# A two-layer decoder trunk: the order of turns, copies and subtractions in its mixers

## The edit

In the second mixer's first two groups (g = 0 and 1) each turn stands one piece later. At the last piece before the output projection of the second mixer (behind the last piece of `uq7`) a head's `probs` step comes before `rows`. At the first piece of the output projection VectorE takes the other steps, among them turn 37, before `scores`. At the first piece of `k2` in the first mixer `probs` comes before the weight split. The set of instructions stays the same.

```diff
         if g < 7:
-            at(b[1] + 1, ("turn", k))
-            at(b[1] + 2, ("turn", q))
-            at(b[1] + 3, ("turn", ropes))
+            first = 2 if g < 2 else 1
+            at(b[1] + first, ("turn", k))
+            at(b[1] + first + 1, ("turn", q))
+            at(b[1] + first + 2, ("turn", ropes))
...
-    plan[AT1["o0"] - 1].sort(key=lambda step: ("turn", "rows", "probs", "split").index(step[0]))
+    plan[AT1["o0"] - 1].sort(key=lambda step: ("turn", "probs", "rows", "split").index(step[0]))
...
             plan.setdefault(n, []).insert(0, ("split", 0))
+    plan[AT0["k2"]].sort(key=lambda step: ("probs", "split").index(step[0]))
     return plan
...
                             ins.then_inc(x_added, 1)
-                        for what, arg in steps_after(n):
+                        steps = steps_after(n)
+                        if n == AT1["o0"]:
+                            steps = sorted(steps, key=lambda step: step[0] == "scores")
+                        for what, arg in steps:
                             if what == "split":
```

## The computation

```python
def mla_mixer(h, positions, w_down, q_a_g, kv_a_g, w_uq, w_ukv, q_g, k_g, w_o):
    down = h @ w_down
    c_q, c_kv, k_pe = jnp.split(down, [Q_LORA_RANK, Q_LORA_RANK + KV_LORA_RANK], axis=-1)
    c_q, c_kv = rmsnorm(c_q, q_a_g), rmsnorm(c_kv, kv_a_g)
    q = to_heads(c_q @ w_uq, N_MLA_HEADS)
    kv = to_heads(c_kv @ w_ukv, N_MLA_HEADS)
    k_nope, v = kv[..., :QK_NOPE_DIM], kv[..., QK_NOPE_DIM:]
    ...
    q, k = rmsnorm(q, q_g), rmsnorm(k, k_g)
    ...                          # rotary positions on the last 64 of q and k
    o = causal_softmax_attention(q, k, v)
    return o @ w_o

def reference(x, ...):
    for layer in range(DEPTH):
        h = rmsnorm(x, ln_mix_g[layer])
        x = x + (sb_fox_mixer(h, ...) if layer % 2 == 0 else mla_mixer(h, ...))
        h = rmsnorm(x, ln_mlp_g[layer])
        x = x + jnp.square(jax.nn.relu(h @ w_up)) @ w_down
    return x
```

## The kernel as it stood

| what | value |
|---|---|
| time, median of 3 runs | 2089.99 us (2089.73 to 2090.76) |
| the profiled execution, its own time | 2089.66 us |
| its span in the trace | 2087.9 us |
| TensorE matmuls, busy | 2074.0 us, 99% |
| VectorE busy | 1381.6 us, 66% |
| ScalarE busy | 1058.0 us, 51% |
| GpSimd busy | 85.7 us, 4% |
| mean granted TensorE clock | 1.000 |
| chain that ended last | TensorE 98%, VectorE 1%, ScalarE 1% |

### Its profile

How to read it: one execution, slowest core, us unless ns; L and a number is a source line. 1 busy time by engine, 2 the same in 40 slices (tenths; PEclk the granted TensorE clock), 3 DMA queues, 4 the chain that set the end, 5 groups by cost and what they waited for, 6 DMA issues and landing times.

```text
span 2087.9 us, 25717 instructions
## 1 busy us (share of the span) xinstructions
PE 2074.0 (99%) x10422; PEld 1757.4 (84%) x10422; DVE 1381.6 (66%) x1765; ACT 1058.0 (51%) x1508; POOL 85.7 (4%) x133
## 2 busy tenths in 40 slices
PE   8999999999999999999999999999999999999999
PEld 7887888888888888888888898888888888888887
DVE  6545455566866866785555687556785786686677
ACT  6545565444544544454445676444544454454453
POOL 0000000000000000000000255000000000000000
PEclk9999999999999999999999999999999999999999
DMA  8544454655556565565655533455565556556554
GB/s 284 176 148 162 162 162 145 196 174 192 203 184 198 183 218 182 181 222 182 197 186 171 157 125 123 161 182 182 181 222 182 201 199 188 198 181 206 178 181 162
DMA packets 198478, 381.96 MB, mean 183 GB/s; under 512 B 10892, under 2 KB 17112, under 8 KB 198360
## 3 DMA queue, kind: packets, MB, share of 16 engines
q1 hardware_dynamic: 198312, 380.29, 55.8%
q10 hardware_dynamic: 48, 0.02, 0.0%
HBM read 378.19 MB, written 2.10 MB: 182 GB/s over the span
## 4 chain that ended last, share of the span: by engine, by line
PE 98%; DVE 1%; ACT 1%; DMA 0%; issue 0%; POOL 0%; SPq 0%; DVEq 0%; ACTq 0%; POOLq 0%
PE psum L1503 23%; PE psum L1434 15%; PE psum L1436 15%; PE psum L1435 15%; PE psum L1506 11%; PE psum L1724 5%; PE psum L1725 5%; PE psum L1723 5%; PE psum L1567 1%; PE psum L1653 1%; PE psum L1521 1%; DVE halves L987 0%; PE psum L1630 0%; PE psum L1476 0%; PE psum L1654 0%; PE psum L1614 0%
## 5 line engine op out<-in xcount | busy, mean ns | idle before, releaser
L987 DVE TENSOR_TENSOR halves<-raw,halves 128x1024 fp32r<-128x1024 f32 (+1 forms) x724 | 865.2, 1203 | 526.7 <-ACT halves L700 520.7
L700 ACT CAST halves<-raw 128x1024 fp32r<-128x1024 f32 (+1 forms) x724 | 736.1, 1026 | 720.4 <-PE psum L1436 381.1
L1503 PE MATMUL psum<-h,halves 128*128 128x512 f32 x2048 | 639.0, 395 | 0.0
L1506 PEld LDWEIGHTS psum<-h,halves 128*128 128x128 f32 x2048 | 380.1, 188 | 87.6
L1506 PE MATMUL psum<-h,halves 128*128 128x256 f32 x2048 | 397.9, 278 | 0.0
L1434 PE MATMUL psum<-halves,a 128*128 128x512 f32 x892 | 351.2, 394 | 0.0
L1436 PE MATMUL psum<-halves,a 128*128 128x512 f32 x892 | 347.6, 390 | 0.0
L1435 PE MATMUL psum<-halves,a 128*128 128x512 f32 x892 | 347.2, 389 | 0.0
L1503 PEld LDWEIGHTS psum<-h,halves 128*128 128x128 f32 x2048 | 314.3, 189 | 2.8
L1434 PE MATMUL psum<-halves,h 128*128 128x512 f32 (+1 forms) x508 | 201.8, 397 | 0.0
L1436 PEld LDWEIGHTS psum<-halves,a 128*128 128x128 f32 x892 | 167.4, 188 | 35.4
(11 more groups left out here) (231 smaller groups left out, 1667.0 us busy)
## 6 DMA issues: line engine op xcount, KB each, us to landing
raw<-in_mlp_w_up SPq DMA_DIRECT2D x128, 1024.0 KB, 5.2
raw<-in_mlp_w_down SPq DMA_DIRECT2D x128, 1024.0 KB, 5.2
raw<-in_sf_w_in SPq DMA_DIRECT2D x45, 1024.0 KB, 5.0
raw<-in_sf_w_o SPq DMA_DIRECT2D x16, 1024.0 KB, 5.1
raw<-in_mla_w_o SPq DMA_DIRECT2D x16, 1024.0 KB, 5.1
raw<-in_mla_w_down SPq DMA_DIRECT2D x8, 1024.0 KB, 5.0
raw<-in_mla_w_ukv SPq DMA_DIRECT2D x8, 1024.0 KB, 5.4
raw<-in_mla_w_uq SPq DMA_DIRECT2D x8, 768.0 KB, 4.6
```

The costliest lines, as they stand in the source:

```text
L700: nc.scalar.copy(half_piece(n, 0), raw_piece(n)).then_inc(hi_done, 1)
L987: v.tensor_tensor(half_piece(n, 1), raw_piece(n), half_piece(n, 0).bitcast(F32), ALU.subtract)\
L1503: last = mm(bank, half_piece(n, 0)[:, cols], src[:, k].rearrange("p s t -> p (s t)"), start=(k == 0), stop=(k == KT - 1))
L1506: last = mm(bank[:, T:2 * T], half_piece(n, 1)[:, cols], src[:, k, 0], start=False, stop=False)
```

## A guess before measuring

TensorE, busy in 99% of the span, was taken to set the time, with only its short mixer gaps to win. The terms 0.9 + 1.0 + 0.3 = 2.2 us gave 2087.9 us, range 2086.2 to 2089.8.

## Timing with the edit

The edit hardly moved the run time (+0.49%).

The kernel with the change took 2100.6 us (median of 5 runs, 2099.69 to 2102.18) beside 2090.28 us (5 runs, 2089.73 to 2090.95) for the kernel before: a ratio of 1.0049, with a 95% interval of 1.0038 to 1.0061. It became 10.3 us slower. In the profiled executions the span went from 2087.9 to 2098.1 us, 10.2 us more, with the same 25717 instructions. The mean granted TensorE clock went from 1.000 to 0.998.

The account below looks back on a forecast made before the run.

Parts of the forecast that it names:

- TensorE's gaps are all there is to win: Both mixers: the TensorE waits that the change aims at add up to 4.3 us, 0.2% of 2089.99 us.
- The first mixer, 0.9 us: Step k2: head's subtraction ahead of a 1.22 us weight subtraction brings ScalarE's exponential earlier; whole 0.9 us wait counted.
- The first two groups, a gain of 1.0 us: Second mixer: k_tok waits, 1.2 us, go; one of two 0.8 us eviction waits may; 1.0 of 2.0 us counted.
- Before the output projection, a gain of 0.3 us: Probabilities' copy before queries' eviction saves 0.7 us, early turn 37 a 0.8 us wait, k_tok later; 0.3 us net.
- The way to the other side: Second mixer's first groups: scores and next turns wait longer for VectorE, late k_tok adds its wait; near 2091 us.

## Looking back

### Why the prediction was wrong

It said 2087.9 us, 0.1% faster; the kernel took 2100.6 us, 0.5% slower.

The main cause: in the second mixer the rotary turn (the transposition of a group's rotary parts) of each of the first two groups was moved behind ScalarE's eviction of the next group's queries, and that eviction waits for this very turn, because all groups share one query buffer. The same move put VectorE's copies of the turned rotary keys, which the scores need, behind the next group's statistics, which wait for ScalarE. At the first of the two places ScalarE idled 4.07 us for the turn, VectorE 3.79 us for ScalarE, and TensorE 4.91 us for VectorE's copies; at the second place TensorE idled 3.92 us for them. Behind these waits its clock was at the lower level (0.50), which by an estimate from the clock's rows cost 4.0 us more. With only the two rotary turns moved, and nothing else of the change, the kernel took 2102.3 us beside 2090.1. With the whole change and a second query buffer it took 2089.5 us, and with the whole change but the rotary turns at their old place, ahead of the eviction and the statistics, 2090.9 us.

- That only order changes, and that TensorE's gaps are all there is to win (4.3 us): no run contradicts it as a bound on the gain. It was no bound on the loss, since order alone can make new gaps.
- The first mixer, 0.9 us from the head's subtraction in front of the weight split: right. There the head's subtraction started at 193.66 us instead of 194.79 and the wait of 0.9 us is gone; the last such subtraction of the mixer, in an order that did not change, started at 229.1 us instead of 230.2. The time that this step alone is worth was not measured.
- The first two groups, a gain of 1.0 us: this step failed. It looked at the waits of the moved turns (for `k_tok`, the keys that GpSimd scales, and for VectorE's reads) and not at who waits for a turn elsewhere. The two waits for `k_tok` did go, and one for VectorE's read remained, as foreseen; it had been 0.65 us in these groups, not the 0.8 us that the prediction took (that was the one before the output projection), and became 1.0 us. But the change with the turns back at their old place took 2088.5 us, so moving them cost 12.1 us.
- Before the output projection, a gain of 0.3 us: right in its parts, but with no net gain in the waits. Those of 0.7 and 0.8 us went and a new one of 1.5 us for `k_tok` came, as the late scaling had suggested. Together with the first mixer the kernel without the moved turns was 1.6 us under the kernel before, where 0.9 + 0.3 had been counted; the interval of that run reaches just past no difference (0.9982 to 1.0001), so the agreement shows little.
- The way to the other side, scores and turns that wait for VectorE, ending near 2091 us: the right place and the wrong price; a time slower by over 0.2% had been given a chance of 0.02. With a second query buffer the waits were 1.4 and 1.5 us, which VectorE's own order and that kernel's longer scaling of the queries (1.88 us instead of 0.96) account for together; the rest came with the shared buffer and the clock, neither of which was in the sum.

### What to carry to other kernels

Before a step is moved past another, list every wait on its semaphore, in all engines: a wait that only guards the reuse of a buffer shows no idle time while the step comes early, and it becomes a chain through several engines once the step comes after the one that waits. A wait that a trace doesn't show is not a wait that isn't there. And where TensorE runs without gaps, a gap of some microseconds can cost more than its own length: here two waits of 8.8 us together brought an estimated 4.0 us of lower clock.

### What the runs showed of the hardware

That waits of this size would move the clock was not in the prediction. In the mixers, through waits of up to 2.2 us, TensorE's granted clock stayed at 1.00 (the change with the rotary turns at their old place); behind waits of 3.92 and 4.91 us it was at 0.50 of full speed while TensorE was already busy again, and products of 128x384, which start 0.17 to 0.18 us apart and take 0.34 us in the trace at the upper level, started 0.32 us apart and took 0.52 us.
